# Slot gates inside the transposing matmul, 2 MB expert transfers, spread routing logits, 16-column selection, and the recurrence's gates on four 64 by 64 tiles

### Which function is being tuned?

```python
def rg_lru(x, wa, ba, wx, bx, lam):          # 16 blocks of 64 channels
    xb = x.reshape(B, S, LRU_BLOCKS, LRU_BLOCK_WIDTH)
    r = jax.nn.sigmoid(jnp.einsum('bsni,nij->bsnj', xb, wa).reshape(B, S, LRU_WIDTH) + ba)
    i = jax.nn.sigmoid(jnp.einsum('bsni,nij->bsnj', xb, wx).reshape(B, S, LRU_WIDTH) + bx)
    log_a = -LRU_C * r * jax.nn.softplus(-lam)
    a = jnp.exp(log_a)
    b = jnp.sqrt(-jnp.expm1(2.0 * log_a)) * (i * x)
    _, h = lax.associative_scan(combine, (a, b), axis=1)
    return h

def moe_ffn(h, wg, bg, we, be, w_gate, w_up, w_down):
    g_logits = xt @ wg + bg                              # 4 groups
    g_idx = jnp.argmax(g_logits, axis=-1)
    e_logits = (xt @ we + be).reshape(-1, 4, 4)
    e_sel = jnp.take_along_axis(e_logits, g_idx[:, None, None], axis=1)[:, 0]
    top_v, top_i = lax.top_k(e_sel, 2)                   # top 2 of the group's 4 experts
    w_top = jax.nn.softmax(top_v, axis=-1) * g_w
    for e in range(16):
        act = jax.nn.silu(xt @ w_gate[e]) * (xt @ w_up[e])
        out = out + combine[:, e:e + 1] * (act @ w_down[e])

def hybrid_layer(x, ...):
    proj = rmsnorm(x, norm1) @ w_in        # q, k, v of 3 attention groups, u, g, merge gates
    ...                                    # attention beside conv -> rg_lru -> * gelu(g)
    x = x + mixed @ w_out
    return x + moe_ffn(rmsnorm(x, norm2), ...)
```

### What was edited?

- Recurrence: each 128 by 128 block-diagonal product becomes two 64 by 64 products, so a channel tile has four matmuls, each on a quadrant of its own; the second gate's halves come out swapped and ScalarE puts them back in two halves. One channel tile is done at each of the steps 5 to 12, and what follows on ScalarE and VectorE moves to steps 13 to 21.
- Experts: the weights lie as 48 transfers of 2 MB a layer, one for each place of the ring; the first fill is issued in another order.
- The two transposes of the 0/1 matrix and the two small matmuls for the slots' weights become two float32r matmuls of 160 columns (identity, high and low part of the combine weights); VectorE sums the parts.
- The expert selection works on 16 columns instead of 4, with two fewer operations; the tables of identity and weights take three more.
- The early part of the routing logits is placed at two points of the last dense unit instead of one, and the first half-split of the first layer goes ahead of its normalisation.

```diff
+        def gate_out(w, c):
+
+            return bank[(2 * c + w) % 3][:, 0:S]
+
+        def block_rows(b):
+
+            return slice(b * HD, b * HD + HD)
...
+            def load_double(flow, j, row):
+                eng.dma_start(ring[j], experts[ds(row + j, 1), :, :].rearrange("o p n -> (o p) n")
+                              ).then_inc(flow.unit_in[j], 16)
...
-                for m in range(AHEAD):
-                    eng.wait_ge(flow.unit_used, before + (m + 1))
-                    load_unit(flow, m, row)
+                for j in range(RING):
+                    eng.wait_ge(flow.unit_used, before + (2 * j + 2))
+                    load_double(flow, j, row)
...
-                    if 39 <= u < 42:
-                        load_first(l, [(3, 12, 13)[u - 39]])
+                        load_first(l, 6)
                 eng.wait_ge(pv_done, l * 4 + 4)
-                load_first(l, (14, 15, 5))
-                for u, m in ((W_UNITS - 3, 2), (W_UNITS - 2, 0), (W_UNITS - 1, 1)):
+                load_first(l, 7)
+                for u, j in ((W_UNITS - 3, 1), (W_UNITS - 1, 0)):
                     eng.wait_ge(low_ready, l * W_UNITS + (u + 1 + SLOTS))
-                    load_first(l, [m])
-                for u in range(W_UNITS - SLOTS, W_UNITS):
+                    load_first(l, j)
+                for u, doubles in ((W_UNITS - 2, (4,)), (W_UNITS - 1, (3, 5))):
                     eng.wait_ge(w_used, l * W_UNITS + (u + 1 + SLOTS))
-                    load_first(l, (6 + u % SLOTS, 6 + SLOTS + u % SLOTS))
+                    for j in doubles:
+                        load_first(l, j)
                 eng.wait_ge(h2_low, l * 4 + 4)
-                load_first(l, [4])
+                load_first(l, 2)
...
-                    nc.scalar.activation(pt_01[i % 2], bank[2][:, 0:S], ACT.Copy).then_inc(flow.pt_ready, 1)
+                    nc.scalar.activation(pt_01[i % 2].rearrange("p (t n) -> p t n", t=NT),
+                                         bank[2][:, 0:320].rearrange("p (t n) -> p t n", t=NT)[:, :, 0:P], ACT.Copy).then_inc(flow.pt_ready, 1)
...
+                for half, t in [(0, 0), (1, 0), (0, 1), (1, 1)] if l == 0 else [(0, 0), (0, 1), (1, 0), (1, 1)]:
+                    squares(l, half, t)
+                split_first(l, 0)
...
-                                ps = pS[:, (c % 3) * 512:(c % 3) * 512 + 512]
-                                nc.scalar.activation(rg[:, c, :], ps[:, 0:S], ACT.Tanh, scale=0.5,
+                                nc.scalar.activation(rg[:, c, :], gate_out(0, c), ACT.Tanh, scale=0.5,
                                                      bias=cur[:, C_BA + c:C_BA + c + 1]).then_inc(r_ready, 1)
-                                nc.scalar.activation(ig[:, c, :], ps[:, S:2 * S], ACT.Tanh, scale=0.5,
-                                                     bias=cur[:, C_BX + c:C_BX + c + 1]).then_inc(i_ready, 1)
-                        if p == 9:
+                                for b2 in range(2):
+                                    into, there = block_rows(b2), block_rows(1 - b2)
+                                    ins = nc.scalar.activation(ig[into, c, :], gate_out(1, c)[there, :], ACT.Tanh,
+                                                               scale=0.5, bias=cur[there, C_BX + c:C_BX + c + 1])
+                                ins.then_inc(i_ready, 1)
+                        if p == 13:
...
-                        ins = nc.vector.tensor_copy(ws[rows, :], bank[2][rows, S + a:S + a + 1])
+                        parts = bank[2][rows, 0:320].rearrange("p (t n) -> p t n", t=NT)[:, :, P:P + 32].rearrange(
+                            "p t (h e) -> p e t h", h=2)[:, 2 * i + a, :, :]
+                        ins = nc.vector.tensor_reduce(ws[rows, :], parts, AX.XY, ALU.add)
...
-                chain.link(nc.vector.tensor_tensor(goh[:, :, :], four.unsqueeze(1).to_broadcast([P, NT, EG]),
-                                                   gf[:, :, 0:1].to_broadcast([P, NT, EG]), ALU.is_equal))
-                goh4 = goh[:, :, :].unsqueeze(3).to_broadcast([P, NT, EG, EG])
-
-                chain.link(nc.vector.tensor_tensor(
-                    r16[:, :, :].rearrange("p t (g j) -> p t g j", g=EG),
-                    lg[:, :, EG:20].rearrange("p t (g j) -> p t g j", g=EG), goh4, ALU.mult))
-                chain.step(nc.vector.tensor_reduce(
-                    e8[:, :, 0:EG], r16[:, :, :].rearrange("p t (g j) -> p t j g", g=EG), AX.X, ALU.add))
-                top8(e8, em, ei)
+                chain.link(nc.vector.tensor_tensor(other[:, :, :], group_of.unsqueeze(1).to_broadcast([P, NT, NE]),
+                                                   gf[:, :, 0:1].to_broadcast([P, NT, NE]), ALU.not_equal))
+                chain.step(nc.vector.scalar_tensor_tensor(e16[:, :, :], other[:, :, :], NEG, lg[:, :, EG:20],
+                                                          ALU.mult, ALU.add))
+                top8(e16, em, ei)
...
-                chain.link(nc.vector.tensor_tensor(oh_sum[:, :, :], oh[:, 0, :, :], oh[:, 1, :, :], ALU.add))
-                nc.vector.tensor_tensor(sel[:, :, :].rearrange("p t (g j) -> p t g j", g=EG), goh4,
-                                        oh_sum[:, :, :].unsqueeze(2).to_broadcast([P, NT, EG, EG]), ALU.mult
+                nc.vector.tensor_tensor(sel[:, :, :], oh[:, 0, :, :], oh[:, 1, :, :], ALU.add
...
+                chain.link(nc.vector.tensor_tensor(comb[:, :, :], oh[:, 0, :, :], oh[:, 1, :, :], ALU.add))
+                chain.link(nc.vector.tensor_copy(with_comb[:, :, P:P + NE], comb[:, :, :]))
+                nc.vector.tensor_copy(with_comb[:, :, 0:P], ident[:, :].unsqueeze(1).to_broadcast([P, NT, P]))
+                nc.vector.tensor_tensor(with_comb[:, :, P + NE:P + 2 * NE], comb[:, :, :],
+                                        with_comb[:, :, P:P + NE].bitcast(f32), ALU.subtract
                                         ).then_inc(comb_ready, 1)
...
-                        nc.tensor.transpose(bank[2][:, t * P:(t + 1) * P], pe_01[:, t, base:base + P].bitcast(f32),
-                                            ident[:, :])
-                    for t in range(NT):
-                        ins = mm(bank[2][:, S:S + 2], pe_01[:, t, base:base + P].bitcast(f32),
-                                 comb[:, t, 2 * i:2 * i + 2], start=t == 0, stop=t == NT - 1)
+                        ins = mm(bank[2][:, 160 * t:160 * t + 160], pe_01[:, t, base:base + P], with_comb[:, t, :],
+                                 start=True, stop=True)
...
-                                           {2: lambda: transpose_tile(l, 0), 3: lambda: route_first(l)} if end else {})
+                                           {1: lambda: route_first(l, 0), 2: lambda: transpose_tile(l, 0),
+                                            3: lambda: route_first(l, 1)} if end else {})
...
-                        if p in (18, 19):
-                            for c in range(4 * (p - 18), 4 * (p - 18) + 4):
+                        if p in (20, 21):
+                            for c in range(4 * (p - 20), 4 * (p - 20) + 4):
...
-                        if 5 <= p <= 8:
-                            for c in range(2 * (p - 5), 2 * (p - 5) + 2):
+                        if 5 <= p <= 12:
+                            for c in (p - 5,):
                                 if c == 0:
                                     eng.wait_ge(bd_in, l * 16 + 16)
                                 eng.wait_ge(conv_ready, l * 8 + c + 1)
-                                if c >= 3:
-                                    eng.wait_ge(r_ready, l * 8 + c - 2)
-                                    eng.wait_ge(i_ready, l * 8 + c - 2)
-                                mm(pS[:, (c % 3) * 512:(c % 3) * 512 + S], bd[:, 0, c, :], conv[:, c, :],
-                                   start=True, stop=True)
-                                mm(pS[:, (c % 3) * 512 + S:(c % 3) * 512 + 2 * S], bd[:, 1, c, :], conv[:, c, :],
-                                   start=True, stop=True).then_inc(gate_mm, 1)
+                                if c:
+                                    eng.wait_ge(r_ready, l * 8 + c)
+                                    eng.wait_ge(i_ready, l * 8 + c - 1)
+                                for w in range(2):
+                                    for b2 in range(2):
+                                        rows, to = block_rows(b2), block_rows(b2 if w == 0 else 1 - b2)
+                                        ins = mm(gate_out(w, c)[to, :], bd[rows, w, c, :], conv[rows, c, :],
+                                                 start=True, stop=True)
+                                ins.then_inc(gate_mm, 1)
```

More of the change, by code:

```diff
@@ L45 @@
 PAIR = 12
-UNIT_IN = 32
+DOUBLES = NE * 3
 M_UNITS = NE * 6
@@ L94, in link, with build @@
         self.join()
-DVE_LINKS = 130
-def build(nc, stream, x, small, blockdiag, norm_rows, tables, masks, out):
+DVE_LINKS = 129
```

(85 more changed lines are left out.)

32 lines of the change are left out of this document (11 added, 21 removed).

### What did one profiled run look like?

How to read it: one execution, slowest core, us unless ns; L and a number is a source line. 1 busy time by engine, 2 the same in 40 slices (tenths; PEclk the granted TensorE clock), 3 DMA queues, 4 the chain that set the end, 5 groups by cost and what they waited for, 6 DMA issues and landing times.

```text
span 1073.4 us, 14952 instructions
## 1 busy us (share of the span) xinstructions
PE 1048.5 (98%) x6156; PEld 733.4 (68%) x6156; DVE 521.6 (49%) x736; ACT 400.8 (37%) x532; POOL 8.0 (1%) x24
## 2 busy tenths in 40 slices
PE   8999999999999999999999999999999999999996
PEld 7888889999883434343398888999998634343432
DVE  6859847856741111111187697586566411111112
ACT  6675446555331111111175744465543211111112
POOL 0000000000000000000000000000000000000000
PEclk9999999999989999999999999999999999999999
DMA  9535543435978999999955355433479699999994
GB/s 348 189 128 192 178 173 125 155 126 219 357 274 354 420 422 421 422 420 421 397 197 194 120 197 195 147 115 135 155 292 359 245 422 422 421 421 421 420 422 190
DMA packets 42695, 301.40 MB, mean 281 GB/s; under 512 B 4736, under 2 KB 5376, under 8 KB 6528
## 3 DMA queue, kind: packets, MB, share of 16 engines
q1 hardware_dynamic: 41904, 296.72, 69.7%
q10 hardware_dynamic: 720, 3.67, 0.9%
HBM read 299.33 MB, written 1.05 MB: 280 GB/s over the span
## 4 chain that ended last, share of the span: by engine, by line
PE 86%; DMA 6%; DVE 3%; SPq 3%; issue 1%; ACT 1%; DVEq 0%; ACTq 0%; POOLq 0%; POOL 0%
PE pS L1254 26%; PE pair L1133 8%; PE pair L1135 7%; PE pair L1134 7%; PE pair L1170 7%; PE pair L1171 7%; PE pair L1172 7%; DMA vat<-stream 5%; SPq L280 2%; PE pS L1345 2%; PE pO L1192 2%; PE pS L1358 1%; PE pair L1180 1%; PE pS L1242 1%; PE pO L1431 1%
## 5 line engine op out<-in xcount | busy, mean ns | idle before, releaser
L686 DVE TENSOR_TENSOR low<-raws,high 128x2048 fp32r<-128x2048 f32 x86 | 196.5, 2290 | 109.3 <-ACT high L365 109.2
L365 ACT ACTIVATE high<-raws 128x2048 fp32r<-128x2048 f32 x86 | 164.7, 1917 | 35.5 <-PE pair L1172 15.7
L1133 PE MATMUL pair<-high,act_h 128*128 128x512 f32 x352 | 140.9, 400 | 0.5 <-DVE act_l L968 0.5
L1170 PE MATMUL pair<-act_h,high 128*128 128x256 f32 x480 | 138.2, 288 | 0.1
L1135 PE MATMUL pair<-high,act_l 128*128 128x512 f32 x352 | 137.4, 390 | 0.0
L1134 PE MATMUL pair<-low,act_h 128*128 128x512 f32 x352 | 137.2, 390 | 0.0
L1171 PE MATMUL pair<-act_l,high 128*128 128x256 f32 x480 | 135.7, 283 | 0.0
L1172 PE MATMUL pair<-act_h,low 128*128 128x256 f32 x480 | 135.7, 283 | 0.0
L1254 PE MATMUL pS<-wide,s 128*64 128x512 f32 x576 | 129.0, 596 | 6.4 <-DMA wide<-stream 5.0
L1254 PE MATMUL pS<-raws,s 128*64 128x512 f32 x576 | 128.7, 596 | 0.1
L1254 PEld LDWEIGHTS pS<-wide,s 128*64 128x64 f32 x576 | 39.6, 137 | 83.2 <-issue 70.8
(11 more groups left out here) (227 smaller groups left out, 1444.7 us busy)
## 6 DMA issues: line engine op xcount, KB each, us to landing
raws<-stream SPq DMA_DIRECT2D x160, 1024.0 KB, 6.4
wide<-stream SPq DMA_DIRECT2D x72, 1024.0 KB, 18.5
vat<-stream SPq DMA_DIRECT2D x24, 1024.0 KB, 19.5
s<-stream SPq DMA_DIRECT2D x24, 1024.0 KB, 16.9
vat<-blockdiag ACTq DMA_DIRECT2D x2, 1024.0 KB, 6.8
vat<-norm_rows ACTq DMA_DIRECT2D x3, 512.0 KB, 6.4
xs<-x_in SPq DMA_DIRECT2D x2, 512.0 KB, 4.6
out<-s SPq DMA_DIRECT2D x2, 512.0 KB, 3.0
```

Source lines behind the costliest of these rows:

```text
L365: nc.scalar.activation(high[:, s, :], raws[:, s, :], ACT.Copy).then_inc(high_ready, 1)
L686: nc.vector.tensor_tensor(low[:, s, :], raws[:, s, :], high[:, s, :].bitcast(f32), ALU.subtract).then_inc(low_ready, 1)
L1133: mm(outs[t], xh(k0 + k, t), high[:, slot, w], start=start and k == 0, stop=False)
L1170: mm(o, high[:, slot, w], xh[:, k, :], start=k == 0, stop=False)
```

### What were the times without the change?

| what | value |
|---|---|
| median of three runs | 1075.51 us |
| profiled execution, its own time | 1075.26 us |
| its span in the profile | 1073.4 us |
| TensorE matmul busy | 1048.5 us (98%) |
| VectorE busy | 521.6 us (49%) |
| ScalarE busy | 400.8 us (37%) |
| read from HBM | 299.33 MB, 280 GB/s over the span |

### Did it help?

Change in run time: -0.31%.

The changed kernel takes 1071.69 us (median of 19 runs, 1069.69 to 1074.53) against 1075.39 us beside it. The ratio is 0.9969, interval 0.9962 to 0.9975: 0.3% faster, 3.3 to 3.7 us. The forecast was 1067 us, a saving of 8.5 us.

The account below looks back on a forecast made before the run. The prediction took TensorE to bound the dense stages and transfers the expert stages. It summed 1075.5 - 7 (recurrence's gates) - 1.5 (the rest) = 1067 us, 8 times in 10 between 1058 and 1074; faster 0.83, same 0.07, slower 0.10.

Parts of the forecast that it names:

- 0 to 1 us a layer: Expert stages: the saving predicted from 2 MB transfers, which move the same bytes.
- forecast 7 us: Recurrence's gates, in the TensorE-bound part: the predicted saving, 3.5 us a layer, 7 in both.
- 9.5 us a layer: Recurrence's gates before the change: their predicted cost, 4.7 + 4.8 us, at 0.3 us an instruction.
- My 6 us: Recurrence's gates after the change: cost taken per layer, from 5 to 8 us, for 64 instructions at 0.08 to 0.12 us.
- ScalarE had no room: Recurrence: the prediction gave ScalarE eight more half-tile operations and said it had room for them.
- forecast hidden: Expert stages: slot gates save TensorE about 3 us a layer, nearly all of it becoming waiting for weights.
- The three added table operations, which it named: Before the experts: added table work that may take back the shorter selection's perhaps 0.5 us a layer.
- the later first fill: Start of expert transfers: a later, coarser first fill, named as helping to start the saturated transfers 4 us later each layer.
- the strongest way to the other side: Saturated transfers start 4 us later in each layer and quadrants do not overlap: about 1079 us; slower had chance 0.10.
- 7 + 1.5: Whole kernel: the predicted saving, 7 us from the recurrence's gates in both layers and 1.5 us from the rest.

### Why was the prediction wrong in size, and where the gain came from?

**Main cause of the measured 3.3 to 3.7 us: the 2 MB transfers.** The kernel before with this part alone (2 MB transfers and their order of the first fill) took 1071.26 us against 1075.1 us, ratio 0.9967, where the whole change measured 0.9969. The changed kernel with each transfer split into two of 1 MB took 1077.36 us against 1071.69 us. In the expert stages the supply of weights is the limit. With 2 MB transfers, in rows of 16 KB instead of 8 KB, the saturated transfers moved 428 GB/s instead of 421. With this part alone the first expert stage fell from 210.8 to 208.5 us and the second from 210.8 to 210.2. I had counted "0 to 1 us a layer" because the bytes stay the same. The mistake was to take the 421 GB/s as the ceiling on seeing a DMA share of 1.01. A share of one says that the engines never rest, not that larger packets would not carry more: the share was 1.01 at 421 GB/s and is 1.01 at 428. The Trainium skill, "DMA: Bandwidth & Descriptors", section Bandwidth, lists 341 GB/s for a single transfer of 1 MB and 425 GB/s for one of 16 MB, the same direction; in a queue kept full, as here, the traces show a step of only 1.7% from 1 MB to 2 MB.

**A part of that gain is not the rate.** While the kernel before picks the first layer's experts, its trace shows the granted clock at 0.50 (1.2 GHz) for 6.8 us, which puts the first matmul of the ranking 1.7 us later than with the 2 MB transfers alone. None of the seven other traces, all with the new order of the first fill, has this fall, the one with 1 MB transfers included, so it is not the size of a transfer that removes it. Of 25 executions of the kernel before, the five with a mean granted clock of 0.998 took 1073.7 to 1074.2 us and the twenty with 0.994 to 0.996 took 1074.7 to 1076.3 us. If that clock marks this fall, it is worth about 1.3 us of the 3.7. What keeps the clock up is not shown.

**The gates: forecast 7 us, measured 0.1 us a layer.** This is the step that failed. With the 128 by 128 gates put back the changed kernel took 1071.73 us, and changed it takes 1071.69 us; the stretch that holds the gates took 253.85 and 253.98 us in the two layers with the old gates and 253.75 and 253.86 us with the new. The stretch is the stronger evidence, as the trace with the old gates also lacks the pause between the layers that is told below.
- The old price. I took 9.5 us a layer, 0.3 us an instruction, from busy times. Those reach into the neighbours, since matmuls are pipelined: the old gates start 0.216 us apart and each shows as 0.38 us. The spacing of the dense matmuls around the gates gives 0.86 us a channel tile, 6.9 us a layer.
- The new price. My 6 us is close to the measured 6.3 us, by luck: it had no term for the change of tile shape. Four quadrants do work side by side. Two channel tiles in one train (a row of gate matmuls between two dense ones) take 1.22 us and one takes 0.79, so the second adds only 0.43 us. But each train costs 0.79 - 0.43, about 0.35 us, in addition, and the change made eight trains of four. 8 x 0.79 = 6.3 us, against 6.9. With the same quadrant gates in four trains the kernel took 1066.96 us, 4.7 us less. The Trainium skill, "TensorEngine Tiling (Array Packing)", section Key Properties, says that changing the tiling mode drains TensorE; the traces agree, with 0.35 us for going in and coming back.
- ScalarE had no room at one point: with its additional half-tile operations a rotary transpose waited 0.4 us in each layer. Of the 0.6 us a layer between 6.9 and 6.3 that leaves 0.2, close to the 0.1 us of the stretch.

**The slot gates** (the transposes of the 0/1 matrix and the slots' weights): forecast hidden, and hidden they were. TensorE saves 0.35 us for each pair of experts, and its waits for weights near the end of the first expert stage rise from 1.9 to 4.6 us when only this part is added. With the old slot gates the changed kernel took 1070.04 us, no more than the 1071.69 us with the new ones.

**What took back.** At the start of the first layer, the half-split placed ahead of the normalisation makes TensorE wait 1.1 us for ScalarE inside the transposes. The first dense matmul starts at 13.1 to 13.5 us in every kernel that has it and at 12.3 and 12.6 us in the two that have not. The forecast gave this no term. The three added table operations, which it named, cost one wait of 0.4 us on VectorE ahead of the first layer's expert matmuls; the later first fill cost nothing that the trace shows, as the transfers run at full rate from about 330 us in both kernels. So the strongest way to the other side did not come about; its 1079 us was not added up either, since 4 us in each of two layers on 1075.5 us would be 1083.5 us.

Between the layers TensorE pauses 1.41 us in a row of transposes, and the clock falls behind it: in the profiled execution this place takes 2.5 us more than in the kernel before. The changed kernel with 16 small matmuls added ahead, which only move the later code, shows no pause and took 1069.88 us. In the trace a 16 KB transfer of the instruction queue starts at 538.2 us and takes 1.2 us, up to where the pause begins (539.3 us). The Trainium skill, "Runtime: NRT & Kernel Launch", section Instruction fetch mechanics, says that instructions come in blocks of 16 KiB and that crossing into the next is mostly hidden; here, between the layers, it may not have been. That the fetch is the cause is argued from the place and the shift, not shown by a run of its own, and there is a sign against it: the shifted kernel also has such a transfer during these transposes (536.5 us, 1.3 us long) and does not pause.

What was gained: the stretch from the last routing transposes to the first matmul of the ranking takes 5.9 us instead of 6.2 in the second layer.

**Sum.** Forecast: 7 + 1.5 = 8.5 us. Measured by runs: 3.8 us from the transfers alone, so the other parts together gave about nothing. Added to each other they would read: 0.2 us from the gates, none from the slot gates, 0.3 us a layer from the selection (read from the trace, with no run of its own), less 0.7 us at the start and 1.8 us between the layers. That is 3.8 + 0.2 + 0.6 - 2.5 = 2.1 us, where 3.3 to 3.7 us were measured. The remaining 1.2 to 1.6 us is no more than the uncertainty of the parts, whose intervals are each 2 to 4 us wide. The two profiled executions, 0.7 us apart, can be compared without a rest: changed less before is +0.6 us at the start, -0.6 in the two stretches with the gates (0.4 of it with the old gates too), -1.9 from there to the expert matmuls (1.7 of it where the clock had fallen), -0.4 and -0.9 in the two expert stages, and +2.5 between the layers. That trace overstates what took back: it is 2.8 us above the kernel's median, with a mean granted clock of 0.995 where eleven of the 19 executions had 0.998, and its two stretches of 3.4 us at the lower clock, at 11.5 and 540.6 us, cannot both lie in an execution at 0.998.

The direction held. The step that failed is the 7 us for the gates, which was nearly the whole sum and measured about 0.2 us in both layers; the 0 to 1 us a layer for the transfers, measured at 1.9 with the clock's part in it, was the second.

### What carries over to other kernels?

Price small matmuls by the spacing of their neighbours, not by busy time, and put jobs of another tile shape together: here a train of 64 by 64 matmuls among 128 by 128 ones cost 0.35 us beyond its streaming, and halving the trains was worth 4.7 us, more than the whole change. Where transfers bound a stage, a DMA share of one is no proof that the rate can't rise; try larger transfers with longer rows. Look at the granted clock of both kernels before a microsecond is given to a part of the change. Engine time saved in a stage bound by supply turns into waiting.

### What did the runs show of the hardware that was not expected?

- Transfers of 2 MB in rows of 16 KB against 1 MB in rows of 8 KB, in a saturated queue: 427 to 428 against 421 GB/s over 340 to 480 us in every kernel of either kind, at a DMA share of 1.01 in the kernels of both.
- The sixteen shares of a transfer do not land together, and the stages go with how far apart they land. In the traces' landing records, take the last refill of the third `wide` place. In the changed kernel's first expert stage, which took 210.4 us, its first and last share were 4.2 us apart; with the old gates or the shifted code they were 2.2 and 2.4 us apart, and the stage took 208.2 and 208.4 us. Over the twelve stages of the six kernels with 2 MB transfers, five had shares 2.2 to 2.6 us apart and took 208.2 to 208.6 us; seven had them 3.3 to 4.2 us apart and took 209.8 to 210.4 us. So 2 MB gave between 0.4 and 2.6 us a stage. Why the shares drift apart, and whether that is the cause, stays open.
- A shift of TensorE's code by 16 small matmuls removed a pause of 1.41 us and came with a time 1.8 us shorter, half of what the whole change gave, though the intervals overlap a little.
- The granted clock fell to 0.50 for 6.8 us in the kernel before (309.0 to 315.9 us), although TensorE's matmuls were busy for all of the 9 us before it. Between the layers of the changed kernel it fell after TensorE had been busy for 1.11 of 2 us.
